# Casting copies between DRAM tensors, described in rows of 1024 values

### What is the reference?

```python
p = x @ w_in                      # q, k, v of 3 dilation groups, ssm input, gate logits
y_attn = merge(dilated_attention(rope(q), rope(k), v)) @ w_attn_br
glu = gelu(s5_ssm(u)) @ w_glu
y_ssm = (glu[..., :512] * sigmoid(glu[..., 512:])) @ w_ssm_br
mixed = g0 * y_attn + g1 * y_ssm  # g = sigmoid(gate_logits + b_gate)
h = layer_norm(ALPHA * x + mixed @ w_out)
x = layer_norm(ALPHA * h + (silu(h @ w_ff_gate) * (h @ w_ff_up)) @ w_ff_down)
```

### What does the change do?

The casting copies keep their bytes, their order and their semaphores. Their access patterns change: before, the outermost dimension is the partition (128 entries), with one run of 4096, 8192 or 11264 values in each; after, the outermost dimension is the slice (4, 8 or 11 entries), then the 128 partitions, then a row of 1024 values. A copy of `w_glu`, `w_attn_br` or `w_ssm_br` and one of `ffb` has 4 slices, that of `w_out` 8, each of `fdb` 11.

```diff
+        def rows(t):
+            return t.rearrange("p f d -> f p d")
+
+        def ff_rows(t):
+            return t.rearrange("p (a k) w c -> a p (k w c)", k=2)
+
         def copies(it):
             if it == 0:
                 e.wait_ge(d_ks, 16 * 16)
                 for lo, src in ((0, w_glu_d), (4, w_ab_d), (8, w_sb_d)):
-                    e.dma_start(out=brb[:, lo:lo + 4, :], in_=src).then_inc(d_cb, 16)
+                    e.dma_start(out=rows(brb[:, lo:lo + 4, :]), in_=rows(src)).then_inc(d_cb, 16)
             if it == 1:
-                e.dma_start(out=brb[:, 12:20, :], in_=w_out_d).then_inc(d_cb, 16)
+                e.dma_start(out=rows(brb[:, 12:20, :]), in_=rows(w_out_d)).then_inc(d_cb, 16)
             for kk in {1: (0, 1, 2), 2: (3, 4, 5, 6), 3: (7, 8, 9, 10)}.get(it, ()):
-                e.dma_start(out=ffb[kk], in_=w_ff_d[kk]).then_inc(d_cf, 16)
+                e.dma_start(out=ff_rows(ffb[kk]), in_=ff_rows(w_ff_d[kk])).then_inc(d_cf, 16)
             if it == 4:
-                e.dma_start(out=fdb[:, 0:11, :], in_=w_fd_d[:, 0:11, :]).then_inc(d_cd, 16)
-                e.dma_start(out=fdb[:, 11:22, :], in_=w_fd_d[:, 11:22, :]).then_inc(d_cd, 16)
+                e.dma_start(out=rows(fdb[:, 0:11, :]), in_=rows(w_fd_d[:, 0:11, :])).then_inc(d_cd, 16)
+                e.dma_start(out=rows(fdb[:, 11:22, :]), in_=rows(w_fd_d[:, 11:22, :])).then_inc(d_cd, 16)
```

### Where does the old version spend its time?

One profiled execution on the slowest core, in us unless ns is written; L12 is line 12 of the kernel. 1 busy time (PEld: TensorE's weight loads), 2 busy tenths in 40 slices (PEclk: granted clock), 3 DMA queues, 4 the chain that ended last, 5 costly groups with the idle time before them and its releaser, 6 DMA issues.

```text
span 1262.8 us, 20699 instructions; the slowest of 8 cores (1254.3 to 1262.8 us)
## 1 busy us (share of the span) xinstructions
PE 1161.1 (92%) x7496; PEld 601.2 (48%) x7496; DVE 695.0 (55%) x980; ACT 389.1 (31%) x516; POOL 318.5 (25%) x337
## 2 busy tenths in 40 slices
PE   4799889898999954799999999999999999999997
PEld 3564364555575543444444444444444444444443
DVE  5797957687867579732254645472521352153125
ACT  4562343344432243532215153332021111101110
POOL 4203644355554332122215253330000000000000
PEclk9899999998999955899999999999999999999999
DMA  9936989996768962797225328675264136216102
GB/s 160 174 120 153 123 162 122 130 158 79 99 87 118 133 226 70 210 220 243 101 100 201 132 95 300 222 247 188 84 250 151 49 137 228 103 67 233 35 17 84
DMA packets 49442, 183.48 MB, mean 145 GB/s; under 512 B 5728, under 2 KB 20832, under 8 KB 39904
## 3 DMA queue, kind: packets, MB, share of 16 engines
q0 software_dynamic: 12544, 58.23, 28.7%
q1 hardware_dynamic: 36224, 120.78, 28.3%
q10 hardware_dynamic: 576, 3.15, 0.7%
HBM read 192.68 MB, written 57.66 MB: 198 GB/s over the span
## 4 chain that ended last, share of the span: by engine, by line
PE 80%; DVE 8%; issue 5%; DMA 3%; ACT 3%; POOL 0%; DVEq 0%; ACTq 0%; POOLq 0%; SPq 0%
PE ps L1121 24%; PE ps L1142 12%; PE ps L823 9%; PE ps L1046 9%; PE ps L874 7%; PE ps L1088 4%; PE ps L841 3%; PE ps L929 2%; PE ps L1056 2%; PE ps L1061 2%; DVE BM L415 2%; PE ps L860 2%; PE ps L1031 2%; DMA xin<-x 1%; DMA WB<-w_qkv 1%
## 5 line engine op out<-in xcount | busy, mean ns | idle before, releaser
L1121 PE MATMUL ps<-xT,WF 128*128 128x512 bf16 x1408 | 304.7, 379 | 0.0
L1121 PEld LDWEIGHTS ps<-xT,WF 128*128 128x128 bf16 x1408 | 137.7, 98 | 165.6
L823 PE MATMUL ps<-xT,WB 128*128 128x512 bf16 x768 | 180.7, 382 | 10.3 <-DVE RC L350 5.0
L744 DVE TENSOR_TENSOR AT<-ps,SG 128x512 bf16<-128x512 f32 x88 | 60.9, 692 | 209.1 <-PE ps L1121 204.2
L1142 PE MATMUL ps<-Wdn,AT 128*128 128x512 bf16 x704 | 152.6, 379 | 0.0
L1446 POOL TENSOR_SCALAR_AFFINE_SELECT PB<-PB 128x512 bf16<-128x512 bf16 x150 | 102.2, 701 | 122.1 <-ACT PB L1186 122.1
L1186 ACT ACTIVATE PB<-ps 128x1024 bf16<-128x1024 f32 (+1 forms) x96 | 80.2, 835 | 136.6 <-PE ps L841 135.3
L1346 ACT ACTIVATE SG<-ps 128x512 f32<-128x512 f32 x88 | 52.6, 598 | 225.5 <-PE ps L1121 221.9
L1046 PE MATMUL ps<-xT,WG 128*128 128x512 bf16 x512 | 115.7, 379 | 0.0
L823 PEld LDWEIGHTS ps<-xT,WB 128*128 128x128 bf16 x768 | 70.8, 98 | 91.5 <-issue 19.8
L1142 PEld LDWEIGHTS ps<-Wdn,AT 128*128 128x128 bf16 x704 | 68.8, 98 | 83.1 <-issue 0.2
(11 more groups left out here) (158 smaller groups left out, 1353.6 us busy)
## 6 DMA issues: line engine op xcount, KB each, us to landing
WF<-ffb SPq DMA_DIRECT2D x44, 1024.0 KB, 8.1
WG<-gtb SPq DMA_DIRECT2D x24, 512.0 KB, 3.5
ffb<-w_ff POOLq DMA_DIRECT2D x11, 1024.0 KB, 43.5
hscr<-HT POOLq DMA_DIRECT2D x16, 512.0 KB, 5.1
XJ<-hscr SPq DMA_DIRECT2D x16, 512.0 KB, 4.2
WB<-w_qkv POOLq DMA_DIRECT2D x5, 1536.0 KB, 14.8
out<-PRE SPq DMA_DIRECT2D x15, 512.0 KB, 2.7
XJ<-x POOLq DMA_DIRECT2D x14, 512.0 KB, 3.5
```

Of the source, the lines that this page charges most:

```text
L744: e.tensor_tensor(out=AT[:, f, :], in0=PS[1 + 2 * (f % 2)], in1=SG[:], op=ALU.mult).then_inc(v_at, 1)
L823: ins = e.matmul(PS[bank], lhsT=WB[it % 2][:, kt, off:off + 128], rhs=xT[:, kt, tc * 512:(tc + 1) * 512], start=(kt == 0), stop=(kt == NKT ...
L1121: ins = e.matmul(PS[2 * (f % 2) + which], lhsT=WF[kk % NWS][:, kt, which, (f % 2) * 128:(f % 2) * 128 + 128], rhs=xT[:, kt, qt * 512:(qt + ...
```

### What were the times without the change?

| | before |
|---|---|
| time, median of 3 runs | 1267.51 us (1267.24 to 1272.29) |
| time of the profiled execution | 1264.71 us |
| its span (slowest core, core 5) | 1262.8 us |
| spans of the 8 cores | 1254.3 to 1262.8 us |
| TensorE busy | 1161.1 us (92%) |
| VectorE, ScalarE, GpSimd busy | 695.0, 389.1, 318.5 us |
| GpSimd's DMA queue (q0) | 12544 packets, 58.23 MB, 28.7% of 16 engines |
| SyncE's DMA queue (q1) | 36224 packets, 120.78 MB, 28.3% |
| `ffb<-w_ff`, 11 copies, 1024 KB each | 43.5 us median from issue to landing |
| `fdb<-w_ff_down`, 2 copies, 2816 KB each | 44.8 us |

### Did it help?

Run time went up by 1.2%.

The changed kernel took 1284.29 us, the median of 4 runs (1278.42 to 1287.68), against 1269.22 us for 4 runs of the kernel before. The ratio is 1.0115, with a 95% interval of 1.0074 to 1.0157: slower by 1.15%.

The account below looks back on a forecast made before the run. It took TensorE to bound the kernel while the copies run, with DMA engines full. Issue cost and the state stage's wait, with slower draining as a risk, summed to minus 1 to plus 3 us: 1268.5 us, within 1261 to 1279.

Parts of the forecast that it names:

- GpSimd's cost of issuing: GpSimd's 17 issues: 896 more rows cost about 0.4 us, all added rows some 3.6 us, 0 to 1 us on the path.
- The four copies that it called copies of 128 rows: GpSimd's issue times: four copies took 1.98 us, 0.50 us each, set against 0.89 us for a load of 1024 rows.
- its own count of rows: Rows the change adds over 17 issues: 8,576, costing GpSimd some 3.6 us; a transfer has 4 to 11 times as many.
- That the copies' own speed is not on the chain: Copies move later stages' weights ahead; readers start 50 us or more after they land, so copy speed is off the chain.
- The way to slower: few engines because of an outermost dimension of 4, 8 or 11: Last pair loads six engines twice, lands 1.45 times as late, near 467 us; costs 4 to 12 us; chance about 0.3.
- The outcome "slower": Whole kernel slower by over 0.5%, chance 0.30; the last pair's uneven sharing over engines would end at about 1276 us.
- What may come back at the state-space stage: Wait for the state stage's first load: if shorter rows drain faster or let other queues in, at most part of 4.19 us.

### Why was the prediction wrong?

It forecast 1268.5 us, within 1261 to 1279 us, and gave 0.57 to a change within 0.5%; the changed kernel took 1284.29 us, slower by 1.15% and above the range.

The main cause: at block 0 of iteration 3 GpSimd could not issue the fourth `ffb` copy until the `WB` load issued ahead of it had landed, 8.1 to 22.1 us later on the eight cores (20.9 us on the slowest), and attention's masks, which come behind on the same instruction stream, kept TensorE idle (19.0 us there). With that one copy issued at block 8 instead, and all else as changed, the kernel took 1265.90 us, ratio 1.0003. Whether it is held depends on how many packets a copy gives each of the 16 DMA engines to work off (puts into its ring), 128 in the changed kernel and 2 for an `ffb` copy before. With the copies into `ffb` and `brb` still dealt out over 4 or 8 engines but in longer runs, at most 32 packets per ring, and the pair into `fdb` as changed, no core was held (ratio 0.9982); with `ffb` dealt out over all 16 engines in rows of 256 values, 128 packets per ring, the hold came back (ratio 1.0161).

**GpSimd's cost of issuing.** The prediction took it from the total of rows, at 0.4 us for 896 more, 3.6 us in all, with 0 to 1 us on the path. This is the step that failed. It counted GpSimd's time to issue them and left out that an issue can be held until an earlier transfer has landed, which cost 8.1 to 22.1 us in one place. The term that it did count was mis-sized, too: on core 1 the 17 issues took 18.9 us instead of 8.8, 10.1 us more and not 3.6. That this stayed nearly off the path was right: with the held copy moved to block 8 the 17 issues took the same 18.9 us, and the time was that of before. The size follows another number than the rows: a copy of 512 rows and one of 1408 rows took the same 1.1 us, each with 128 packets per ring, where 0.50 us was the time of a copy of two packets per ring. The four copies that it called copies of 128 rows were copies of 32 packets each. And by its own count of rows the change adds 8832, not 8,576; in packets it makes 11008 out of 1120, 9888 more. Neither slip changes the outcome.

**That the copies' own speed is not on the chain.** Right, as far as the times tell. With all copies dealt out as in the changed kernel and only the hold taken away, their slower landing moved the time by 0.03%, inside its interval.

**The way to slower: few engines because of an outermost dimension of 4, 8 or 11.** The mechanism is real. The packets of 4 B fit it exactly in five kernels, and with the last pair changed alone that pair landed up to 80.2 us after its issue on core 1, 57.6 before, a factor of 1.4 where 1.45 was worked out; in the changed kernel it was up to 91.9 us there, 63.0 to 91.9 on the eight cores. Its price was mis-sized: 4 to 12 us were given, and with the last pair changed alone the kernel took 1267.58 us, ratio 1.0016 (0.9997 to 1.0035), some 2 us. The outcome "slower", with its chance of 0.30 and its 1276 us, came nearer than the forecast by luck: what acted was the hold, which this way does not contain.

**What may come back at the state-space stage.** The prediction let at most part of the 4.19 us come back that this stage waits for its first load, `UL`. Nothing came back there: TensorE waited 8.4 us for `UL` on core 1, before 3.2. In the five experiments that wait was 2.8 to 7.6 us on the cores, before 2.4 to 3.7, and none of them was slower by more than 0.2% unless GpSimd was held. Nor is the longer wait a mark of uneven dealing: with short rows over all 16 engines it was 2.8 to 7.6 us, and the kernel took 1263.22 us, ratio 0.9986.

**Left open.** Why the hold falls on the fourth copy of iteration 3 and not on that of iteration 2, whose copies and `WB` load are the same in number: there GpSimd idled for 0.25 us only, although that `WB` load took until 305.4 us to land on core 1. So a plain limit on what is outstanding does not explain it, and the place reached in the rings may matter. The traces show when the hold ends, not what GpSimd looks at; that a full ring stops it is the reading that fits the experiments, and is not shown. Nor was it tried whether all copies have to be changed for the hold, or those of some iterations only. Iteration 3 loses a little more than the hold itself (22.2 us against 20.9 on core 1). TensorE's clock can be part of it: on core 1 it is granted at 0.50 (1.2 GHz) from 336 to 350 us, while TensorE idles, still at 0.52 from 350 to 354, and in full from 354 to 358. Nor is it explained why the two kernels with even dealing or long runs came out 0.14% and 0.18% under the kernel before.

### What carries over to other kernels?

- Before reshaping an access pattern, work out the descriptors that each ring gets: with an outermost dimension of 4, 8 or 11, as here, every engine's ring fills as fast as that of a working one, by the packet counts. An outermost dimension of 16 gives short rows and even dealing at no cost (ratio 0.9986 here).
- A queue of GpSimd that also carries masks or additions for TensorE should not be filled ahead in one burst. When issues can be held, spread them: moving one copy by eight blocks was worth the whole 1.15%.
- When an engine idles and the profile names no releaser, look for what ends at the same moment on every core. Here it was the last packet of a load, 0.6 to 0.7 us earlier, 16 times out of 16.

### What did the runs show of the hardware that was not expected?

- A GpSimd transfer whose outermost dimension is 4, 8 or 11 comes with 4-byte packets beside its data: for each engine without data as many as a working engine has rows. The counts agree in all kernels (25120 with all copies so, 2592, 8096 and 8224 with some, 1312 with none); that these packets lie on the engines without data is inferred.
- The time to issue a casting copy grows with the packets per ring and not with its rows or bytes: 0.50 us at 2 packets, 0.62 to 0.70 at 32, 0.87 at 88, and 1.0 to 1.2 us at 128, for 1 MB as for 2.75 MB.
- Casting copies from DRAM to DRAM in rows of 4 KB read and 2 KB written were little slower than in pieces of 22 KB written: with 16 engines in both, the last pair landed after 59.0 to 62.8 us on the eight cores instead of 52.0 to 58.2, and the times of the kernels agree within 0.3%.
